# Four layers on one core: the rms factor taken behind the first product, and two adjoining norms made one

### What does this kernel compute?

```python
def rmsnorm(x, g):                       # rms_norm(x, w) is the same
    y = x * rsqrt(mean(x * x, axis=-1, keepdims=True) + 1e-6)
    return y * g

def even_layer(x, ...):                  # layer 1
    q, k, v, u, z_a, z_b = split(rmsnorm(x, norm_even_g) @ w_in)
    ...                                  # chunked attention, S5, GLU
    return x + concatenate([o_a, o_b]) @ w_out

def odd_layer(x, ...):                   # layer 2
    q, k, v, z, f_logit = split(rmsnorm(x, norm_odd_g) @ w_in)
    log_f = log_sigmoid(f_logit + b_forget)
    ...                                  # attention with a cumulative forget gate
    return x + (o * silu(z)) @ w_out

x = rmsnorm(x, final_norm_g)             # end of the first block
h = rms_norm(x, norm_w[0])               # layer 3: HGRN2 and sparse attention
...
x = x + y
h = rms_norm(x, norm_w[1])               # layer 4: RG-LRU
...
x = x + y
return rms_norm(x, final_norm_w)
```

### What does the change do?

ScalarE writes x times the norm's weight ("raw") next to its squares, block by block, into free tiles of `mix`. Each layer's first product reads raw, and its result in PSUM is multiplied by 1/rms. The sum of squares goes through TensorE after the ninth matmul of that product. VectorE makes h as raw times 1/rms, in seven instructions of one to four tiles where there were sixteen, and scales the first product's result between them. In the second layer the first product is that of the forget logits. In the third layer one norm stands for two: with m the mean of x², and g the final norm's weight, x is multiplied by g·g' and by 1/sqrt(mean(x²g²) + eps·(m + eps)). ScalarE therefore also makes squares of x·g. x itself is replaced by its final norm only after the third layer's HGRN2 heads. The second product of each layer, inside the loop over heads, now waits for h tile by tile. The last norm of the kernel is as before.

```diff
+        raw, raw_last = mix[:, 16:32, :], mix[:, 0:16, :]
 # TensorE
+            def norm_pair(out_n):
+                pe.wait_ge(ssq_ready, after(out_n + 1))
+                pe.matmul(bank[7][:, 0:T], ones, ssq[:, :], start=True, stop=True)
+                pe.matmul(bank[7][:, T:2 * T], ones, square_sum[:, 0, :], start=True, stop=True)\
+                    .then_inc(sum_ready, 1)
+
+            def unscaled(stationary, dst, x_raw, raw_from, between=None):
+                for k in range(KT):
+                    pe.wait_ge(raw_ready, after(raw_from + k + 1))
+                    mm = pe.matmul(dst, stationary(k), x_raw[:, k, :], start=k == 0, stop=k == KT - 1)
+                    if between is not None and k == 8:
+                        between()
+                mm.then_inc(used, 1)
...
-                product(even1, i, 1, bank[1])
+                product(even1, i, 1, bank[1], h_from=0)
...
-            product(even1, 0, 0, bank[0], h_from=0)
+            wait_load(pe, even1, 0, 0)
+            unscaled(lambda k: tile(even1, 0, k), bank[0][:, 0:T], raw, 0)
...
-            norm(0)
             wait_load(pe, forget, 0, 0)
-            for k in range(KT):
-                pe.wait_ge(h_ready, after(KT + k + 1))
-                mm = pe.matmul(bank[6][0:HEADS, 0:T], at(7, k * HEADS, (k + 1) * HEADS), h[:, k, :],
-                               start=k == 0, stop=k == KT - 1)
-            mm.then_inc(used, 1)
+            unscaled(lambda k: at(7, k * HEADS, (k + 1) * HEADS), bank[6][0:HEADS, 0:T], raw, KT, lambda: norm(0))
...
-                product(odd1, i, 0, bank[0])
+                product(odd1, i, 0, bank[0], h_from=KT)
...
-            norm(1)
-            norm_of_squares(1)
...
-                product(hgrn, i, 1, bank[1])
+                product(hgrn, i, 1, bank[1], h_from=2 * KT)
...
-            product(hgrn, 0, 0, bank[0], h_from=3 * KT)
+            wait_load(pe, hgrn, 0, 0)
+            unscaled(lambda k: tile(hgrn, 0, k), bank[0][:, 0:T], raw, 2 * KT, lambda: norm_pair(1))
...
+                    unscaled(lambda k: tile(rg, 0, k), bank[0][:, 0:T], raw_last, 3 * KT, lambda: norm(2))
 # ScalarE, in block_reads
+                            if scaled is not None:
+                                for c in range(2):
+                                    k = ds(4 * n + 2 * q + c, 1)
+                                    two = s.activation(sq_scaled[:, c, :], x[:, k, :].rearrange("p a t -> p (a t)"),
+                                                       ACT.Square, scale=scaled[:, k])
+                            two.then_inc(sq_ready, 1)
+                        if g is not None:
+                            for c in range(2):
+                                k = ds(4 * n + 2 * q + c, 1)
+                                keep_raw(x[:, k, :].rearrange("p a t -> p (a t)"), g[:, k],
+                                         x_raw[:, k, :].rearrange("p a t -> p (a t)"))
 # ScalarE, first layer
                 s.activation(mix[:, 4 * c:4 * c + 4, :], x[:, 4 * c:4 * c + 4, :], ACT.Square).then_inc(squares, 1)
+                for k in range(4 * c, 4 * c + 4):
+                    keep_raw(x[:, k, :], pcol("g_even", k, 1), raw[:, k, :])
 # VectorE
+            def scale(x_raw, first=None):
+                for k, n in ((0, 1), (1, 1), (2, 2), (4, 2), (6, 2), (8, 4), (12, 4)):
+                    v.tensor_tensor(h[:, k:k + n, :], x_raw[:, k:k + n, :],
+                                    rstd[:, :].unsqueeze(1).to_broadcast([P, n, T]), ALU.mult).then_inc(h_ready, n)
+                    if k == 6 and first is not None:
+                        v.wait_ge(used, done(first, 0, 1))
+                        v.tensor_tensor(bank[0][:, 0:T], bank[0][:, 0:T], rstd[:, :], ALU.mult)\
+                            .then_inc(first_scaled, 1)
...
-            norm(1, "g_odd", h, h_ready)
+            rms(1)
+            scale(raw)
             v.wait_ge(used, done(forget, 0, 1))
-            then(v.tensor_scalar(fl[:, 0, :], bank[6][0:HEADS, 0:T], pcol("b_forget")[0:16, :], None, ALU.add))
+            then(v.tensor_tensor(fl[:, 0, :], bank[6][0:HEADS, 0:T], rstd[0:HEADS, :], ALU.mult))
+            then(v.tensor_scalar(fl[:, 0, :], fl[:, 0, :], pcol("b_forget")[0:16, :], None, ALU.add))
...
-            norm(2, "g_final", x, h_ready)
-            norm(3, "g_even2", h, h_ready)
+            rms_pair(2)
+            scale(raw, hgrn)
+            v.wait_ge(first_scaled, after(2))
```

More of the change, by code:

```diff
@@ L308, in program @@
         block_pair, square_sum = w3, w4
+        sq_scaled, scaled_sum = w5, w8
+        raw, raw_last = mix[:, 16:32, :], mix[:, 0:16, :]
         landed = [ctx.enter_context(nc.semaphore(f"landed{s}")) for s in range(SLOTS)]
@@ L334, in program @@
         rms_guess = signal("rms_guess")
+        raw_ready, first_scaled = signal("raw_ready"), signal("first_scaled")
+        g_made = signal("g_made")
+        pair_mean, final_mean, final_guess = signal("pair_mean"), signal("final_mean"), signal("final_guess")
         h_ready = signal("h_ready")
@@ L396, in program @@
         bgh = sb("bgh", [P, PAIRS])
+        g_both = sb("g_both", [P, KT])
         rgt = sb("rgt", [P, 6, 2 * RGB])
@@ L510, in norm, with norm_of_squares @@
                 pe.matmul(bank[7][:, 0:T], ones, ssq[:, :], start=True, stop=True).then_inc(sum_ready, 1)
-            def norm_of_squares(n):
+            def norm_pair(out_n):
[10 more added lines that the diff above has]
+                mm.then_inc(used, 1)
+            def norm_of_squares():
                 for k in range(KT):
                     if k % 4 == 0:
-                        pe.wait_ge(squares, after(4 * n + k // 4 + 1))
+                        pe.wait_ge(squares, after(k // 4 + 1))
                     mm = pe.matmul(bank[7][:, 0:T], ones, mix[:, k, :], start=k == 0, stop=k == KT - 1)
@@ L594, in _ @@
             pe.wait_ge(ones_in, 16)
-            norm_of_squares(0)
+            norm_of_squares()
             def pair(i, last):
@@ L875, in _, with rg_block @@
             out_proj(fast3, 4, 4, range(16, 24), range(24, 32), sums3b, 24)
-            norm(2)
-            with pe.Fori(0, RGB) as i:
+            def rg_block(i, first):
                 pe.wait_ge(xb_ready, after(2 * i))
-                product(rg, i, 0, bank[0][:, 0:T], h_from=4 * KT)
-                product(rg, i, 1, bank[1][:, 0:T])
+                if first:
+                    wait_load(pe, rg, i, 0)
+                    unscaled(lambda k: tile(rg, 0, k), bank[0][:, 0:T], raw_last, 3 * KT, lambda: norm(2))
+                else:
+                    product(rg, i, 0, bank[0])
+                product(rg, i, 1, bank[1], h_from=3 * KT if first else None)
                 pe.wait_ge(rgg_used, after(i))
-                product(rg, i, 2, bank[4][:, 0:T])
+                product(rg, i, 2, bank[4])
                 pe.wait_ge(xc_ready, after(2 * i + 2))
@@ L892, in _ @@
                 mm.then_inc(used, 1)
-                product(rg, i, 3, bank[5][:, 0:T])
+                product(rg, i, 3, bank[5])
+            rg_block(0, True)
+            with pe.Fori(1, RGB) as i:
+                rg_block(i, False)
             pe.wait_ge(rg_mixed, after(RGB - 1))
@@ L911, in norm, with norm_pair, keep_raw, block_reads @@
                 s.activation(rstd[:, :], rstd[:, :], ACT.Exp, scale=-0.5).then_inc(rms_guess, 1)
-            def block_reads(f, turns, first, squares):
+            def norm_pair():
+                st.mark(s.activation(unused[:, :], ccol("eps"), ACT.Ln))
+                st.settle()
+                s.wait_ge(pair_mean, after(1))
+                st.mark(s.activation(rstd[:, :], nv, ACT.Ln))
+                st.settle()
+                s.activation(rstd[:, :], rstd[:, :], ACT.Exp, scale=-0.5).then_inc(rms_guess, 1)
+                s.wait_ge(final_mean, after(1))
+                st.mark(s.activation(sq[:, 0, :], ssq[:, :], ACT.Ln))
+                st.settle()
+                s.activation(sq[:, 0, :], sq[:, 0, :], ACT.Exp, scale=-0.5).then_inc(final_guess, 1)
+            def keep_raw(block, g, dst):
+                s.activation(dst, block, ACT.Copy, scale=g).then_inc(raw_ready, 1)
+            def block_reads(f, turns, first, squares, g=None, x_raw=None, scaled=None):
                 with s.Fori(0, turns) as n:
@@ L916, in block_reads @@
                     for q in range(2):
-                        g = f.first + 2 * i + q
+                        n_pair = f.first + 2 * i + q
                         s.wait_ge(used, done(f.ph, i, 7 * q + 1))
-                        s.wait_ge(later_read, after(5 * g - 1))
+                        s.wait_ge(later_read, after(5 * n_pair - 1))
                         s.activation(kept, bank[3 * q][:, 0:P], ACT.Copy).then_inc(first_read, 1)
                         s.wait_ge(used, done(f.ph, i, 7 * q + 5))
-                        s.wait_ge(x_added, after(g))
+                        s.wait_ge(x_added, after(n_pair))
```

(85 more changed lines are left out.)

### What did one profiled run look like?

The page is one execution under the profiler, slowest core; times in us unless marked ns, Lnnn a source line. Parts: engine busy times, 40 slices in busy tenths (PEclk is TensorE's granted clock), DMA queues, the critical chain, the costliest instruction groups (busy, mean ns, idle before and its releaser), DMA issues.

```text
span 2877.0 us, 45480 instructions
## 1 busy us (share of the span) xinstructions
PE 2788.7 (97%) x17298; PEld 2522.9 (88%) x17298; DVE 1164.4 (40%) x2816; ACT 562.9 (20%) x1242; POOL 217.0 (8%) x451
## 2 busy tenths in 40 slices
PE   7999989899999999799999999999999998999997
PEld 6888878889999999699999999888888998888897
DVE  5667665510000035445444441111113564444555
ACT  2121210111111110333333320112111001222211
POOL 0111100000000000122222220000000000000000
PEclk9999999999999999899999999999999999999998
DMA  6334333444444335233333326333332444444442
GB/s 226 130 134 146 131 117 104 176 146 137 140 146 146 135 142 190 73 131 129 126 124 129 127 97 238 118 132 117 123 125 74 170 157 161 142 157 149 152 167 102
DMA packets 63348, 400.41 MB, mean 139 GB/s; under 512 B 6704, under 2 KB 13376, under 8 KB 16960
## 3 DMA queue, kind: packets, MB, share of 16 engines
q1 hardware_dynamic: 62976, 397.58, 39.4%
q0 software_dynamic: 320, 2.11, 0.2%
HBM read 397.56 MB, written 2.11 MB: 139 GB/s over the span
## 4 chain that ended last, share of the span: by engine, by line
PE 91%; issue 5%; DVE 2%; ACT 1%; POOL 0%; DMA 0%; POOLq 0%; DVEq 0%; ACTq 0%; SPq 0%
PE psum L494 49%; PE psum L530 18%; PE psum L503 12%; PE psum L733 2%; PE psum L890 1%; PE psum L584 1%; PE psum L684 1%; PE psum L517 1%; PE psum L834 1%; PE psum L617 1%; PE psum L591 1%; PE psum L607 1%; PE psum L796 0%; POOL w L1139 0%; PE psum L832 0%
## 5 line engine op out<-in xcount | busy, mean ns | idle before, releaser
L494 PE MATMUL psum<-h,ring 128*128 128x256 f32 x7168 | 1596.9, 381 | 14.3 <-DVE h L1232 14.3
L494 PEld LDWEIGHTS psum<-h,ring 128*128 128x128 f32 x7168 | 1349.4, 191 | 204.7 <-issue 28.5
L503 PEld LDWEIGHTS psum<-ring,h 128*128 128x128 f32 x3072 | 350.3, 192 | 2.5 <-issue 0.2
L503 PE MATMUL psum<-ring,h 128*128 128x128 f32 x3072 | 350.9, 275 | 0.0
L530 PE MATMUL psum<-mix,ring 128*128 128x128 f32 x1792 | 214.4, 276 | 0.0
L530 PEld LDWEIGHTS psum<-mix,ring 128*128 128x128 f32 x1792 | 208.0, 193 | 0.1
L1342 DVE CUSTOM_DVE_ANT_0 score<-psum,near 128x128 f32<-128x128 f32 x96 | 29.2, 355 | 314.9 <-PE psum L584 310.3
L530 PE MATMUL psum<-h,ring 128*128 128x128 f32 x1024 | 119.9, 275 | 1.7 <-DVE h L1243 1.4
L530 PEld LDWEIGHTS psum<-h,ring 128*128 128x128 f32 x1024 | 117.0, 192 | 2.1 <-issue 1.6
L1631 DVE COPY_PREDICATED small<-con,psum 128x256 f32<-128x256 uint32 x128 | 56.9, 444 | 84.9 <-PE psum L736 56.7
L1710 DVE SCALAR_TENSOR_TENSOR mix<-psum,gz 128x256 f32 (+1 forms) x16 | 6.8, 425 | 164.7 <-PE psum L835 164.7
(11 more groups left out here) (355 smaller groups left out, 2705.7 us busy)
## 6 DMA issues: line engine op xcount, KB each, us to landing
ring<-w_out SPq DMA_DIRECT2D x80, 1024.0 KB, 5.3
ring<-w_odd SPq DMA_DIRECT2D x64, 1024.0 KB, 4.9
ring<-w_hgrn SPq DMA_DIRECT2D x64, 1024.0 KB, 4.9
ring<-w_even SPq DMA_DIRECT2D x48, 1024.0 KB, 4.9
ring<-w_nsa SPq DMA_DIRECT2D x48, 1024.0 KB, 4.9
ring<-w_rg SPq DMA_DIRECT2D x40, 1024.0 KB, 4.9
ring<-w_cmp_in SPq DMA_DIRECT2D x8, 1024.0 KB, 4.9
ring<-w_rgg SPq DMA_DIRECT2D x10, 512.0 KB, 5.6
```

Of the source, the lines that this page charges most:

```text
L494: mm = pe.matmul(dst[:, 0:T], tile(ph, n, k), h[:, k, :], start=k == 0, stop=k == KT - 1)
L503: mm = pe.matmul(dst[:, tt * P:(tt + 1) * P], h[:, k, tt * P:(tt + 1) * P], tile(ph, n, k), start=k == 0, stop=k == KT - 1)
```

### How long did it take before?

| what | value |
| --- | --- |
| time, median of 3 runs | 2879.44 us (2878.25 to 2880.69) |
| the profiled execution: its time, its span | 2878.84 us, 2877.0 us |
| TensorE matmul busy | 2788.7 us, 97% |
| VectorE, ScalarE, GpSimd busy | 40%, 20%, 8% |
| mean granted TensorE clock | 0.987 |
| one product (16 matmuls of 128x256) without a wait | 6.91 us |
| TensorE's waits for the first tile of h (L494), 3 times | 14.3 us |
| the same wait of the forget product (L695), once | 4.7 us |
| TensorE's waits for the sum of squares (L510), 4 times | 12.5 us |
| TensorE's waits for squares (L517), first and third layer | 11.8 and 6.9 us |

### What did the forecast say?

The prediction took TensorE, busy for 97% of the span, to bound the kernel. Gains of 22 (third layer), 4.5 (second), 8.5 (last) and 5.5 us (first) sum to 40.5, or 2839; it predicted 2840 us, range 2832 to 2852.

### Did it help?

Change in run time: -1.4%.

The changed kernel takes 2839.0 us (median of 4 runs, 2838.43 to 2839.61); the kernel before, run beside it, 2878.99 us (4 runs). The ratio is 0.9861, 95% interval 0.9846 to 0.9875: 40 us less. The profiled execution took 2838.43 us with a span of 2836.6, 40.4 under the span of before. TensorE is busy 98% of the span; its mean granted clock is 0.993, where it was 0.987. Its busy time fell by 14.3 us (2788.7 to 2774.4), the time in which it does no matmul by the other 26.1.

The account below looks back on a forecast made before the run.

Parts of the forecast that it names:

- Only the stretches around four norms count: Whole kernel: only the four places where TensorE stands still or runs slowly between layers decide the sum, 40.5 us.
- Third layer: Second norm, its squares and both waits go: 23.5 us, less 1.5 for VectorE's late gate chain, so 22 us.
- Last layer: Last layer's norm: a 4.74 us wait and 2 us of slow matmuls become a wait of about 1.5: 8.5 us.
- First layer: First layer's norm: the 4.78 us wait goes, but ScalarE's sixteen copies and perhaps late weights cost some: 5.5 us.
- Second layer: Forget product run ahead starts the first query product 8.8 us earlier; logits and mask row give back 4.3: 4.5 us.
- The 640 waits inside the loops are free: Inside the layers' loops: the 640 added waits should cost nothing, since their producer is long done.
- The strongest way to a slower time: Loops: the 640 waits cost 0.07 us each, 45 us, giving about 2884 us; slower had chance 0.02.

### Why was the prediction right?

The main cause of the 40 us: in the kernel before, TensorE stood still at each of four norms for the chain from the end of the sum of squares to the first scaled tile of h (Ln, a table load, Exp, a Newton step, the first scaling; 4.7 us), and at the three norms that follow an output product also for the sum itself (3.1 us). In the third layer it did so for two norms. One of its waits for a sum, which the change takes away:

```profile
1159.87 1.22 PE L510 MATMUL psum<-ssq,con 128*128 128x256 f32 x2 [3.13 <-DVE ssq L1336]
```

The idle times of this kind in the trace before add up to 35.3 us (4.8 + 7.9 + 14.8 + 7.9 by layer), after to 6.5. The new first product, work that had to be done anyway, runs in that time. Two smaller parts come with it: the squares of the second norm are no longer summed (9.56 us, of which 6.91 at full speed), and fewer matmuls run slowly. An estimate from the two traces, of a gain of 40.4 us in the span: 26 are time without a matmul, 7 the work left out, and some 8 the slow matmuls (11.6 us around the norms before; 1.9 in the third layer's second product and 1.6 in the last output product are left), less half a us for the merged norm's second sum.

With the merged norm and the copies, but every first product still behind its norm, the kernel took 2868.95 us, 10.3 less than before: 12.8 less in the third layer, 3.2 more in the first. So about 30 of the 40 need the early product. That it is the overlap which pays, and not the order as such, shows in the changed kernel with the sum moved behind the whole first product: it took 2848.32 us, 9.3 more, and in the second layer the next product's start moved by as much as the sum had, 3.0 us.

Point by point, as forecast and as measured:

- **Only the stretches around four norms count; forecast 40.5 us less, measured 40.0.** The other stretches moved by under 1 us each, but for the last output product (below). The copies that ScalarE makes inside the output products cost nothing: the second layer's output product takes 100.11 us before and after, while ScalarE's busy time went from 562.9 to 588.4.
- **Third layer: 23.5 us from the second norm, its squares and both waits, less 1.5 because the first head's chain of gates on VectorE would start late; forecast 22.** Measured 21.5. With the merged norm alone it was 12.8, so the early product gave 8.7. The first product ended 9.1 us after the output product, and 1/rms was ready 1.6 us later, as forecast (9.1 and 1.5); the second product began 2.2 us behind the first. But that product then took 8.8 us, not 6.9, so that the two ended 20.2 us after the output product, where 18.3 were forecast. The 1.5 taken off for the gates did not show, because the slow product hid it: with TensorE kept at work in those waits the product took 7.24 us, and a wait of 0.65 us for the gates appeared. So here the size came out by luck: one cost was left out, another was put too high, and they nearly cancel.
- **Last layer: a wait of 4.7 us becomes one of about 1.5, and 2 us of slow matmuls go; forecast 8.5.** Measured 8.1: the wait of 4.74 us became 1.67, that for the sum (3.1) went, and the slow matmuls went with them.
- **First layer: the same wait goes, but ScalarE makes sixteen copies first, and weights may be late; forecast 5.5.** Measured 5.8. The copies do cost: with the product back behind the norm the two products ended 3.2 us later than before. The product's early place hides that. The weights were there in time.
- **Second layer: the query product starts 8.8 us earlier, but 4.3 come back because the forget logits, and with them the mask row, wait for 1/rms; forecast 4.5.** This is the step that missed. The mechanism was right, its size was not. The query product started 8.5 us earlier, TensorE gave back 1.9 us of it, not 4.3, at the first probabilities (1.73 us of it a wait), and the gain was 6.5. The logits' scaling began 4.2 us after the query product's start, not some 6, and the mask row came 4.9 us later than before when both are counted from that start (23.4 us behind it, not 18.5). Of these it had 2.4 in hand, as the forecast had allowed for. The forecast left out that the first probabilities had been ready 0.9 us before TensorE asked for them. In the kernel before, mask row, scores, probabilities and the matmul that reads them:

```profile
603.23 0.71 POOL L1154 TENSOR_TENSOR near<-con,mix 128x256 f32<-128x256 f32 x1
...
606.35 0.29 DVE L1342 CUSTOM_DVE_ANT_0 score<-psum,near 128x128 f32<-128x128 f32 x1 [17.31 <-PE psum L584]
...
608.45 0.55 DVE L1347 TENSOR_SCALAR prob<-prob,pinv 128x128 f32<-128x128 f32 x2
...
609.88 0.49 PE L591 MATMUL psum<-con,prob 128*128 128x128 f32 x3
```

- **The 640 waits inside the loops are free.** They are: a turn of the loop takes the same before and after, 49.97 us in the first layer (from 99.55 and from 93.70), 29.51 in the second (643.55 to 673.06, and 630.68 to 660.19), 32.84 in the third (from 1214.24, and from 1212.65). The strongest way to a slower time did not happen; its price of 0.07 us for each wait stood in no row, and the loops show nothing of it.
- **Unforeseen: 1.6 us in the last output product**, which the change does not touch (118.62 to 120.25 us). It nearly cancels the 2 us that the second layer gave above its forecast; that the total came within 1 us is in part this luck.

**The clock.** The granted clock is a part of the gain, and a lesser one. In the kernel before it was, as a mean, 0.70 from 567 to 584 us, over the second layer's norm, and 0.68 from 1157 to 1182, over the third's; for some us behind those norms it was 0.50, the level of 1.2 GHz and not 2.4, and a matmul of 0.43 us took 0.85 (two records). With TensorE kept at work in those waits by matmuls without use, the unchanged kernel took 2867.09 us, 12.1 less. In the changed kernel the stretches of the second layer and of the first part of the third stand at 1.00. Each line below gives a stretch, its length, the busy time of each engine with its instructions, the granted clock, and the DMA's share and GB/s, before and then after:

```profile
567.00:584.00 17.00, 9.57 (x34) 3.89 (x34) 9.83 (x23) 4.29 (x6) 0.00 (x0) 0.70 0.12 49
...
1157.00:1182.00 25.00, 10.78 (x34) 8.18 (x34) 11.82 (x29) 12.17 (x15) 0.00 (x0) 0.68 0.12 42
...
1168.00:1171.00 3.00, 2.98 (x7) 2.44 (x8) 3.00 (x9) 1.98 (x2) 0.00 (x0) 0.50 0.00 0
```
```profile
560.20:569.40 9.20, 7.71 (x34) 3.13 (x33) 4.21 (x10) 5.08 (x8) 0.00 (x0) 1.00 0.25 102
...
1143.70:1155.20 11.50, 8.21 (x38) 6.60 (x37) 6.15 (x14) 7.83 (x13) 0.00 (x0) 1.00 0.34 110
1155.20:1164.00 8.80, 8.79 (x34) 7.47 (x35) 8.29 (x15) 3.10 (x4) 0.00 (x0) 0.81 0.23 97
```

The Trainium skill, page "TensorE: Matmul & The Clock Gate", Part 1, says that the throttled state is the default and that activity releases the throttle. The trace agrees: the slow matmuls stand behind waits, and work without use in the waits takes them away.

Of the chain of 4.7 us, 1.28 is a load of ScalarE's table between Ln and Exp. The Trainium skill, page "ScalarE: Activation LUTs", "What ACT_TABLE_LOAD costs", gives about 1283 ns for the load itself; the trace agrees, with 1.28 us in each norm of both kernels:

```profile
564.89 0.47 ACT L933 ACTIVATE rstd<-psum,con 128x256 f32<-128x256 f32 x1 [0.52 <-PE psum L516]
565.38 1.28 ACT L935 ACT_TABLE_LOAD   x1
566.67 0.42 ACT L935 ACTIVATE rstd<-rstd 128x256 f32<-128x256 f32 x1
```

### What carries over to other kernels?

Where a per-token factor stands ahead of a product over channels, it can be applied behind it: the product then runs on data that is ready and fills the wait for the factor, but only as far as the factor's own chain is started early, so put the sum into the middle of the product and not at its end (9.3 us here). Count a norm by what TensorE waits for, link by link, and add the slow matmuls that follow each wait (here 11.6 us over four norms). What else hangs on the moved product, here a mask row made from its result by way of VectorE and a DMA, is worth pricing with all its reserves, since each reserve left out makes the loss look larger.

### What did the runs show of the hardware that was not expected?

Short waits can bring the low clock too, and not always. In the third layer of the changed kernel waits of 1.10 and 2.19 us, with nine matmuls of work (4.2 us) between them, were followed by slow matmuls (8.83 us for a product, clock 0.81); in layers two and four waits of 1.56 and 1.67 us were followed by products at full speed.

The last output product begins behind the same 0.87 us wait in both kernels, and took 118.62 us before and 120.25 after. Its first eight matmuls of 128x128 took 2.02 us before and 3.29 after; the clock of its first 25 us was 1.00 before and 0.93 after:

```profile
2740.43 2.02 PE L530 MATMUL psum<-ring 128*128 128x128 f32 x16 [0.87 <-DVE near L1296]
```
```profile
2698.11 3.29 PE L552 MATMUL psum<-ring 128*128 128x128 f32 x16 [0.87 <-DVE near L1377]
```

Of the four experiments one had it as well (120.24 us, the changed kernel with the third layer's waits filled), three had not (118.62). What decides it was not tried.
